# Hybrid encoder trunk: the sliding-window stage as a fixed sequence, and the norm's factors computed per token and turned into rows

## The edit

The sliding stage is no longer merged by weights: each of its 18 units has one projection (the first has two) between its turns and its values, and gates, splits and lows are placed by hand in units 11 to 17. The sums of squares are computed per token (tokens in partitions, 16 equal columns), root and refinement run on one number per token, and the factors are turned into rows of all partitions by a transpose of a broadcast column. Sums and transposes of a boundary stand inside projections (WITHIN). In the first layer the same transpose takes the place of a product of ones with a diagonal. Every second low of the norm is made by GpSimd, as are the lows of the first two weight tiles. The first weight splits of layer 2 stand before the norm of its second chunk, and the loads of weights, spills and swaps follow the list of steps.

```diff
-EARLY_OUTS = {(0, 0): ("SAV", 14), (1, 0): ("ST", 17, "main"), (0, 1): ("SAV", 17)}
+EARLY_OUTS = [(0, 0), (1, 0), (0, 1)]
 ADDED = [(0, 0), (1, 0)]
-PACE = 1.25, 1.25
...
-    steps = [S[0], T[0], C[0], S[1], T[1], C[1], S[2], T[2], C[2], ("split_w", 0), S[3], T[3]]
-    steps += [("in_root", 0), ("in_refine", 0), ("in_diag", 0), ("in_row", 0), C[3], T[4], T[5]]
+    steps = [S[0], T[0], C[0], S[1], T[1], C[1], S[2], T[2], C[2], S[3], T[3], ("in_root", 0), ("in_refine", 0)]
+    steps += [("in_row", 0), C[3], ("split_w", 0), ("split_w", 1), T[4], T[5]]
...
-            start = [("norm", 1, 0)] + norm_pieces(1, 0) + v[0] + [("norm", 2, 0)] + g[0] + norm_pieces(2, 0)
-            return [start, v[1] + g[1], v[2] + g[2]] + q + k
+            c1, c2 = norm_pieces(1, 0), norm_pieces(2, 0)
+            start = [("split_w", 1)] + v[0] + c1[:4] + [("norm", 2, 0)] + c1[4:7] + g[0] + c1[7:]
+            start += c2[:7] + v[1] + c2[7:] + g[1] + v[2] + g[2]
+            return [start] + q + k
...
-    def swa_attention(first, last):
-
-        out = []
-        for n in range(first, last):
+    def swa_attention(fill):
+
+        high = lambda *parts: [("split",) + part for part in parts]
+        low = lambda *parts: [("split_low",) + part for part in parts]
+        extra = {11: high((0, 0), (0, 1)) + low((0, 0)),
+                 12: high((0, 2)) + low((0, 1), (0, 2)),
+                 13: [("gate", 0)] + high((0, 3), (1, 0)),
+                 14: low((0, 3)) + high((1, 1), (1, 2)),
+                 15: low((1, 0), (1, 1)) + high((2, 0), (2, 1)),
+                 16: [("gate", 1)] + high((1, 3), (2, 2)) + low((1, 2), (1, 3)),
+                 17: low((2, 0), (2, 1), (2, 2))}
+        out = fill[0] + [("SZ", 0)] + fill[1] + [("SZ", 1), ("SD", 0)]
+        fill = fill[2:]
+        for n in range(len(UNITS)):
             if n + 1 < len(UNITS):
                 out.append(("SD", n + 1))
+            out += [("ST", n, part) for part in (("main", "meta") if UNITS[n][1] != META_UNIT else ("meta",))]
+            out += extra.get(n, [])
+            for _ in range(2 if n == 0 else 1):
+                out += fill.pop(0)
             if n + 2 < len(UNITS):
                 out.append(("SZ", n + 2))
-            out += [("ST", n, part) for part in (("main", "meta") if UNITS[n][1] != META_UNIT else ("meta",))]
-            out += lagged([], [("SAV", n)])
-        return [(WEIGHT[step[0]], step) for step in out]
+            out.append(("SAV", n))
+            if n == len(UNITS) - 2:
+                out.append(("add", 0, 0))
+        for rest in fill:
+            out += rest
+        return out + [("gate", 2), ("split", 2, 3), ("add", 1, 0), ("split_low", 2, 3)]
 
     def merge(weighted, fill, lead, pace=1.0):
 
@@ -230,34 +251,16 @@
...
-    steps += window[12] + [("SZ", 0)] + lagged([], []) + window[13] + [("SZ", 1), ("SD", 0)]
-    steps += merge(swa_attention(0, HALF), window[14:24], 0.3, PACE[0])
-    late = merge(swa_attention(HALF, len(UNITS)), window[24:], 0.3, PACE[1]) + lagged([], [])
...
+    flush = lagged([], [])
+    tail = window[12:30]
+    tail[-1] = tail[-1] + flat(window[30:])
+    tail[0] = flush + tail[0]
+    steps += swa_attention(tail + [[("proj", IN_TILES + i, c)] for i, c in EARLY_OUTS])
...
-        if not last and (i, c) == (KT - 2, 1):
-            steps += [("norm", 0, 1)] + norm_pieces(0, 1)[:5]
-        if not last and (i, c) == (KT - 1, 1):
-            steps += norm_pieces(0, 1)[5:]
+        if not last:
+            steps += boundary_steps(i, c)
         if last:
             steps += out_steps(i, c)
     return steps
+
+
+def boundary_steps(i, c):
+
+    c0 = norm_pieces(0, 1)
+    return {(KT - 1, 0): [("norm", 0, 1)],
+            (KT - 2, 1): c0[:5],
+            (KT - 1, 1): c0[5:],
+            (KT - 2, 2): [("split_w", TILES), ("norm", 1, 1)]}.get((i, c), [])
 
 
 def out_steps(i, c):
@@ -293,6 +303,12 @@
...
+WITHIN = {("proj", TILES - 2, 1): {4: ("norm", 0, 1), 7: ("norm_row", 0, 1)},
+          ("proj", TILES - 2, 2): {5: ("norm", 1, 1)},
+          ("proj", TILES - 1, 2): {4: ("norm_row", 1, 1)},
+          ("proj", 1, 0): {1: ("norm", 2, 0), 5: ("norm_row", 2, 0)}}
+NORM_BLOCK = [100, 128, 128]
...
-                    pe.wait_ge(refined.sem, refined.at(l, 2))
-                pe.matmul(z_bank[:, c % 2, 0:CHUNKS[c][1]], ones[:], dvT[:, chunk_uses(c)],
-                          start=True, stop=True).then_inc(norm_full.sem, 1)
-
+                    pe.wait_ge(u_scaled.sem, u_scaled.at(l, KT))
+                n = NORM_BLOCK[c]
+                for b in range(norm_blocks(c)):
+                    a = CHUNKS[c][0] + n * b
+                    ins = pe.matmul(z_bank[0:n, c % 2, 16 * b:16 * b + 16], dvT[:, a:a + n], ones[:, 0:16],
+                                    start=True, stop=True)
+                ins.then_inc(norm_full.sem, 1)
+
+            def norm_rows(l, c, ahead):
+
+                pe.wait_ge(refined.sem, refined.at(l, 1 + 3 * (c + 1) + refined.per_layer * ahead))
+                n = NORM_BLOCK[c]
+                for b in range(norm_blocks(c)):
+                    y = norm_numbers(c, 2)[:, b:b + 1].to_broadcast([n, 128])
+                    ins = pe.transpose(z_bank[:, c % 2, n * b:n * b + n], y, ident[0:n, 0:n])
...
-                pe.wait_ge(in_diag, c + 1)
+                pe.wait_ge(in_refined, 4 if c == 0 else 7)
                 if c == 2:
                     pe.wait_ge(u_scaled.sem, u_scaled.at(0, KT))
                 first, last = IN_BLOCKS[c]
                 for b in range(first, last):
                     nq, a = n_queries(b), q_start(b) - CHUNKS[c][0]
-                    ins = pe.matmul(z_bank[:, c % 2, a:a + nq], ones[0:nq, :], in_diagonal(c)[0:nq, b - first, 0:nq],
-                                    start=True, stop=True)
+                    y = in_numbers(3)[0:nq, b:b + 1].to_broadcast([nq, 128])
+                    ins = pe.transpose(z_bank[:, c % 2, a:a + nq], y, ident[0:nq, 0:nq])
                 ins.then_inc(in_row, 1)
 
...
-                            pe.wait_ge(ul_made.sem, ul_made.at(l, 4 * c + k // 2 + 1))
+                            low_made = ul_made[k // 2 % 2]
+                            pe.wait_ge(low_made.sem, low_made.at(l, 2 * c + k // 4 + 1))
+                        if step in WITHIN and k in WITHIN[step]:
+                            kind, chunk, ahead = WITHIN[step][k]
+                            if 0 < l + ahead < DEPTH:
+                                (norm if kind == "norm" else norm_rows)(l, chunk, ahead)
...
-                if c:
-                    act.wait_ge(refined.sem, refined.at(l, 1 + 3 * c))
-                act.activation(PT[:, 0, 0:CHUNKS[c][1]], z_bank[:, c % 2, 0:CHUNKS[c][1]], ACT.Abs_reciprocal_sqrt,
-                               bias=eps[:, 0:1]).then_inc(rooted.sem, 1)
+                act.activation(norm_numbers(c, 0), norm_sums(c), ACT.Abs_reciprocal_sqrt,
+                               bias=eps[0:NORM_BLOCK[c], 0:1]).then_inc(rooted.sem, 1)
...
-                total = z_bank[:, c % 2, 0:width]
-                r, t, y = PT[:, 0, 0:width], PT[:, 1, 0:width], PT[:, 2, 0:width]
+                r, t, y = (norm_numbers(c, i) for i in range(3))
                 k = 1 + 3 * c + refined.per_layer * ahead
-                dve.scalar_tensor_tensor(out=t, in0=total, scalar=D * EPS, in1=r, op0=ALU.add, op1=ALU.mult)\
+                dve.scalar_tensor_tensor(out=t, in0=norm_sums(c), scalar=D * EPS, in1=r, op0=ALU.add, op1=ALU.mult)\
                     .then_inc(refined.sem, 1)
...
             def low(l, c, part, ahead):
-                if l + ahead == DEPTH:
+                if l + ahead == DEPTH or part % 2:
                     return
                 dve.wait_ge(uh_made.sem, uh_made.at(l, 4 * c + part + 1 + 12 * ahead))
                 dve.wait_ge(u_scaled.sem, u_scaled.at(l, KT * (c + 3 * ahead) + 2 * (part + 1)))
                 rows = SPLIT_ROWS[part]
                 dve.tensor_tensor(UL[:, rows, chunk_uses(c)], mix[:, rows, chunk_uses(c)],
-                                  UH[:, rows, chunk_uses(c)].bitcast(F32), ALU.subtract).then_inc(ul_made.sem, 1)
+                                  UH[:, rows, chunk_uses(c)].bitcast(F32), ALU.subtract).then_inc(ul_made[0].sem, 1)
...
 
-            pool.wait_ge(wh_made.sem, 1)
-            pool.wait_ge(w_landed[0].sem, landed(0))
-            pool.tensor_tensor(WL[:, 0, :, :], w_raw[:, 0, :, :], WH[:, 0, :, :].bitcast(F32), ALU.subtract)\
-                .then_inc(wl_made.sem, 1)
+            def split_w(j):
+                pool.wait_ge(wh_made.sem, wh_made.at(0, j + 1))
+                pool.wait_ge(w_landed[j].sem, landed(j))
+                pool.tensor_tensor(WL[:, j, :, :], w_raw[:, j, :, :], WH[:, j, :, :].bitcast(F32), ALU.subtract)\
+                    .then_inc(wl_made.sem, 1)
+
+            def low(l, c, part, ahead):
+                pool.wait_ge(uh_made.sem, uh_made.at(l, 4 * c + part + 1 + 12 * ahead))
```

(110 more changed lines are left out.)

34 lines of the change are left out of this document (14 added, 20 removed).

## The program it belongs to

```python
D_MODEL, SEQ, DEPTH, CHUNK, N_META, HEAD_DIM = 1024, 1024, 2, 64, 16, 64   # BATCH = 1
# 8 stick-breaking heads; 8 sliding-window query heads over 2 key/value heads

def rmsnorm(x, g):
    y = x * lax.rsqrt(jnp.mean(x * x, axis=-1, keepdims=True) + NORM_EPS)
    return y * g

def hybrid_layer(h, pos, norm_g, w_in, w_out, sinks):
    u = rmsnorm(h, norm_g)
    proj = jnp.einsum('bld,de->ble', u, w_in)
    sb_q, sb_k, sb_v, sb_g, sw_q, sw_k, sw_v, sw_g = jnp.split(proj, splits, axis=-1)
    sb_o = stick_breaking_attention(sb_q, sb_k, sb_v) * silu(sb_g)     # blocks of 128 queries
    # log_1m = where(causal, log_sigmoid(z) - z, 0); tail = reverse cumsum(log_1m) - log_1m
    # a = where(causal, exp(log_sigmoid(z) + tail), 0); out = a @ v
    sw_o = sliding_window_gqa(rope(sw_q), rope(sw_k), sw_v, sinks)     # 128 keys + 16 meta keys
    # p = softmax([scores_meta, scores_band, sink])[..., :-1]; out = p @ [v_meta, v_band]
    sw_o = sw_o * silu(sw_g)
    return h + jnp.einsum('ble,ed->bld', concat([sb_o, sw_o]), w_out)

def reference(x, meta_tokens, norm_g, w_in, w_out, sinks, final_norm_g):
    h = concat([meta_tokens, x])            # 1040 tokens, float32
    for l in range(DEPTH):
        h = hybrid_layer(h, pos, norm_g[l], w_in[l], w_out[l], sinks[l])
    return rmsnorm(h, final_norm_g)[:, N_META:]
```

## Baseline

| what | before |
|---|---|
| median time, 3 runs | 1291.12 us |
| profiled execution, its own time | 1289.34 us |
| its span | 1287.5 us |
| TensorE busy | 1218.2 us (95%) |
| VectorE busy | 693.3 us (54%) |
| ScalarE busy | 437.4 us (34%) |
| GpSimd busy | 2.5 us, 5 instructions |
| mean granted TensorE clock | 0.964 |

### Profiler output for the unedited kernel

How to read it: one execution, slowest core, us unless ns; L and a number is a source line. 1 busy time by engine, 2 the same in 40 slices (tenths; PEclk the granted TensorE clock), 3 DMA queues, 4 the chain that set the end, 5 groups by cost and what they waited for, 6 DMA issues and landing times.

```text
span 1287.5 us, 22496 instructions
## 1 busy us (share of the span) xinstructions
PE 1218.2 (95%) x8910; PEld 1106.8 (86%) x8910; DVE 693.3 (54%) x1373; ACT 437.4 (34%) x1189; POOL 2.5 (0%) x5
## 2 busy tenths in 40 slices
PE   6899999999999989899979999999999999889998
PEld 6798888988888878789979888888888888768998
DVE  6635455464566464743494554555545746573433
ACT  6223333233343333511141333333334333352112
POOL 0000000000000000000000000000000000000000
PEclk8899999999999897899999999999999999799899
DMA  4611010110013021142321110110101221104303
GB/s 168 225 47 34 18 34 18 34 34 18 18 48 70 18 51 33 45 133 56 133 67 50 34 34 19 33 34 18 34 17 41 51 43 41 44 1 140 76 17 132
DMA packets 101687, 69.31 MB, mean 54 GB/s; under 512 B 37824, under 2 KB 95168, under 8 KB 101584
## 3 DMA queue, kind: packets, MB, share of 16 engines
q1 hardware_dynamic: 100720, 66.55, 17.5%
q10 hardware_dynamic: 864, 1.32, 0.3%
HBM read 49.82 MB, written 12.71 MB: 49 GB/s over the span
## 4 chain that ended last, share of the span: by engine, by line
PE 86%; DVE 6%; ACT 3%; issue 3%; DMA 2%; SPq 1%; ACTq 0%; DVEq 0%
PE psum L805 39%; PE psum L809 19%; PE psum L851 7%; PE psum L880 6%; PE psum L863 6%; PE psum L912 2%; PE psum L942 1%; PE psum L949 1%; DVE mix L1321 1%; PE psum L977 1%; PE psum L924 1%; DMA w_raw<-in_w_out 1%; PE psum L893 1%; DVE WL L1380 1%; ACT P_late L1206 1%
## 5 line engine op out<-in xcount | busy, mean ns | idle before, releaser
L805 PE MATMUL psum<-UH,WH 128*128 128x384 f32 (+2 forms) x1632 | 548.4, 336 | 14.0 <-DVE WH L1376 8.0
L809 PE MATMUL psum<-UH,WL 128*128 128x384 f32 (+2 forms) x1632 | 531.6, 326 | 1.5 <-DVE WL L1380 1.5
L805 PE MATMUL psum<-UL,WH 128*128 128x384 f32 (+2 forms) x1632 | 532.3, 326 | 0.0
L805 PEld LDWEIGHTS psum<-UH,WH 128*128 128x128 f32 x1632 | 314.1, 192 | 28.1 <-DVE WH L1376 9.0
L809 PEld LDWEIGHTS psum<-UH,WL 128*128 128x128 f32 x1632 | 314.2, 193 | 2.8 <-DVE WL L1380 2.7
L805 PEld LDWEIGHTS psum<-UL,WH 128*128 128x128 f32 x1632 | 314.4, 193 | 0.3
L1192 ACT ACTIVATE PT<-psum 128x512 f32<-128x512 f32 (+5 forms) x260 | 116.7, 492 | 34.3 <-PE psum L863 18.3
L1183 ACT ACTIVATE X<-psum 128x264 f32<-128x264 f32 (+9 forms) x240 | 91.1, 431 | 77.3 <-PE psum L851 76.8
L1460 DVE TENSOR_TENSOR_SCAN X<-X,stick 16x16 f32<-16x16 f32 (+5 forms) x144 | 100.4, 737 | 23.2 <-ACT X L1183 22.8
L863 PE MATMUL psum<-ident,X 128*128 128x128 f32 x576 | 91.2, 283 | 3.7 <-ACT Vn L1146 2.7
L1463 DVE TENSOR_TENSOR_SCAN X<-X 128x352 f32<-128x352 f32 (+4 forms) x96 | 86.3, 939 | 7.6 <-ACT X L1183 7.6
(11 more groups left out here) (171 smaller groups left out, 1034.7 us busy)
## 6 DMA issues: line engine op xcount, KB each, us to landing
w_raw<-in_w_in SPq DMA_DIRECT2D x36, 512.0 KB, 3.8
h_spill<-X SPq DMA_DIRECT2D x16, 520.0 KB, 6.3
X<-h_spill SPq DMA_DIRECT2D x16, 520.0 KB, 5.9
w_raw<-in_w_in SPq DMA_DIRECT2D x32, 256.0 KB, 3.7
w_raw<-in_w_out SPq DMA_DIRECT2D x16, 256.0 KB, 3.2
w_raw<-in_w_out SPq DMA_DIRECT2D x32, 128.0 KB, 3.4
vT<-dvT SPq DMA_DIRECT2D x40, 50.0 KB, 2.0
vT<-dvT SPq DMA_DIRECT2D x40, 48.0 KB, 1.9
```

What stands on the lines that cost most here:

```text
L805: pe.matmul(bank[:, 0:width], WH[:, j % 2, k, :], u[:, k, chunk_uses(c)], start=(k == 0 and u is UH), stop=False)
L809: ins = pe.matmul(bank[:, 0:width], WL[:, j % 2, k, :], UH[:, k, chunk_uses(c)], start=False, stop=(k == KT - 1))
```

## Timing with the edit

The kernel now needs 2.7% less time.

The kernel after takes 1255.6 us (median of 4 runs, 1255.15 to 1256.38) against 1291.05 us before on the same chip. The ratio is 0.9731, with a 95% interval from 0.9714 to 0.9748: 35 us faster. The predicted 1263 us was 7 us too high, and the range from 1243 to 1283 us holds the time.

The account below looks back on a forecast made before the run. TensorE, busy for 95% of the span, was taken as the bound, so only idle time and slow clock could be won. Sliding stage 22, boundary 4 and start 2 us sum to 28: 1291 less 28 is 1263 us, between 1243 and 1283.

Parts of the forecast that it names:

- the merge by weights: Sliding stage: hands out projections ahead of units; 9.3 us of waits plus 13.6 us of slow clock in layer 1.
- one projection per unit: Sliding stage: one projection behind every unit's turns should take most waits, then most slow clock, of about 23 us a layer.
- the forecast term of 22 us: Sliding stage: half the waits and slow clock credited, 11 us for each of two layers.
- only the diagonal's own pass goes: Start: of 6.8 us waiting for the diagonals, 2 us credited; squares, roots and refinement stay ahead.
- 4 us were credited: Layer boundary: waits of 4.0 us (first weight split) and 2.0 us (residual sum); earlier split, smaller VectorE passes save 4 us.
- GpSimd's lows: Start: lows on GpSimd save VectorE time but are slower themselves; nothing counted.
- The prediction's rival: Units 11 to 17: splits and lows hold softmax steps, seven units wait about 2 us each; 1300 us; slower: 0.11.

## Review

### Why the prediction was right, and which steps of it missed

**The main cause, as forecast, is the new sequence of the sliding stage.** The prediction said that the merge by weights handed out projections ahead of the units, so that bare units made TensorE wait and its clock fall, and that one projection per unit would take most of both; it credited half, 11 us a layer. Of the 34.2 us by which the span fell, 26.8 us lie in the two stretches that hold the sliding stage (14.9 in layer 1 and 11.9 in layer 2). With the old order of the sliding stage put back alone, the kernel took 1274.0 us against 1255.6 us, and the two stretches 9.9 and 8.5 us more. So 18.4 us of the 26.8 are shown to be the sequence, and the forecast term of 22 us lies between the two. The other 8.4 us come with the rest of the change. The residual's reload in its old place, with the new sequence kept, takes none of it back beyond 0.6 us (the two stretches still gain 13.3 and 12.9 us).

**The even spacing is shown for the first half of the stage.** With nothing changed but the dealing of ten projections over the first nine units, three of which were left bare, the kernel took 1269.4 us. The two stretches were 6.4 and 5.3 us longer, with a wait of 5.4 us and a clock of 0.62 where the even spacing has 0.91. In the kernel before units 7 and 8 are bare, behind a wait of 2.65 us for the low parts of the rotated queries, and the clock is 0.57 over 20 us. In the kernel after that wait is still 2.2 us, but projections stand behind it, and the clock is back at 1.00 within some 10 us: what the bare units cost there is clock and not waiting. The longest wait, 6.1 us, stands elsewhere, ahead of the scores of unit 17. There TensorE had no projection, and VectorE made lows, a weight split and a gate ahead of the softmax. The new sequence changes both, and no run parts them. So at most 11.7 of the 18.4 us are shown to be the spacing, as the tried kernel leaves one more unit bare than the kernel before; for the rest it is argued.

**The waits stayed for the most part; the slow clock about halved.** The prediction expected the even spacing to take most of the waits, and with them most of the slow clock. In the stretch of layer 1 TensorE's idle time only fell from 15.9 to 11.4 us, and its busy time for the same number of matmuls from 182.6 to 171.7 us. The longest gap fell from 6.1 to 3.0 us and the mean granted clock rose from 0.91 to 0.95. Most of that lies at the wait for the low parts of the rotated queries: 8.6 us lost to the slow clock before, 1.7 us after, with a gap of much the same length. That is read from the two traces and was not tried by itself.

**The start was worth 10.5 us and not 2.** The step that failed is "only the diagonal's own pass goes". The pass is 0.4 to 0.7 us, but VectorE takes its instructions in order, and the third diagonal stood behind the second chunk's work, at 38.0 us. In the kernel before TensorE waited 3.6 us for it, and its clock was 0.50 in the 4 us behind. With the old order of the start and the transposes kept, the first scores came at 77.4 us (74.4 after, 84.9 before), and with the diagonals added they came at 82.7 us: 3.0 us for the order and 5.3 us for the diagonals. The remaining 2.2 us were not taken apart; an activation table loaded during the first transfers instead of ahead of the first root (1.28 us, at 11.5 us before and at 1.2 us after) and the order of the transfers lie in them.

**The boundary lost 3.1 us where 4 us were credited.** The wait of 4.0 us for the weight split and that of 2.0 us for the residual did go, as forecast. New ones took their place: TensorE now stands 3.6 us for the factors of the second chunk, whose sums it has made itself inside a projection, while VectorE first works through scales, lows and the weight split. Idle time is 7.7 us before and 8.2 us after; the other 2.5 us are busy time, with 19 more matmuls and a mean clock of 0.96 instead of 0.98. The prediction read which waits the new order removes, and not which it makes.

**GpSimd's lows are a small loss and not a zero.** The prediction counted nothing for them. With all lows of the norm on VectorE the kernel took 1249.35 us, a ratio of 0.9700 (0.9678 to 0.9723) against 0.9731 (0.9714 to 0.9748) with them, and the boundary was 2.4 us and the start 2.5 us shorter. While GpSimd subtracts, a cast on VectorE takes 2.03 us instead of 0.69 and a two-column step 1.71 us instead of 0.16. The whole times overlap within their intervals; the two stretches carry the sign.

The prediction's rival was that splits and lows in units 11 to 17 hold up the softmax in each unit. It did not come about: TensorE waits there once per layer, 2.6 and 2.5 us ahead of unit 16's scores.

The sum came out close in part by luck. The start's 8.5 us too little stood against the boundary's 7.1 us too much, and the sliding stages' 4.8 us too little was left.

What stays open: what brought the wait of 6.1 us of the kernel before; the 8.4 us of the two attention stretches that the old sliding order does not take back; and the last 2.2 us of the start.

### What to carry to other kernels

Where TensorE has filler work beside a latency-bound chain, count how many units of the chain have none, and deal the filler so that no unit is bare: the same ten projections, bunched, cost 12 us of a span of 1253. Price a small operation on an in-order engine by when that engine reaches it and not by its length, and price a TensorE gap with the slow clock behind it. Before work is handed to GpSimd, look at what VectorE does in the same microseconds. Of a new order of steps, ask which waits it makes, and not only which it removes.

### What the runs showed of the hardware

- While GpSimd subtracts in SBUF, instructions of VectorE whose inputs are all in SBUF are held up until it is done: a weight cast took 2.03 us instead of 0.69, and a step on two columns 1.71 us instead of 0.16. Scale steps that read one input from PSUM kept their 0.47 us in the same time. A low of 128 by 800 takes 1.88 us on GpSimd and 0.98 us on VectorE.
- Gaps of TensorE of 3.6 us (kernel before, at the start), 2.3 us (diagonals put back) and 5.4 us (projections bunched) were each followed by windows of granted clock 0.50 to 0.62, close to the lower of its two levels, 1.2 GHz. The length of the one gap doesn't settle it. With the old order of the start and the transposes kept, a gap of 1.75 us was followed by 0.57 over the next 4 us. In the kernel after, a gap of 3.0 us at 409.8 us left the clock at 1.00:

```profile
409.84 0.66 PE L974 MATMUL psum<-ident,P_early 128*128 128x128 f32 x4 [3.04 <-DVE P_early L1571]
```

```profile
408.00:416.00 8.00, 6.16 (x38) 6.14 (x39) 2.54 (x12) 2.05 (x8) 0.00 (x0) 1.00 0.01 2
```
